# Gates of a product-key expert layer: crossed once with half parked in DRAM, or crossed once for each half

### What is the reference?

```python
def peer_ffn(x, w_q, sub_keys, u, v):
    ...
    experts = jnp.take_along_axis(cand_i.reshape(B, S, PEER_HEADS, n_cand), best_pos, axis=-1)
    gate = jax.nn.softmax(best_s, axis=-1)
    ...
    def one_chunk(args):
        xc, ec, gc = args
        h = jax.nn.gelu(jnp.einsum('ted,td->te', u[ec], xc))
        return jnp.einsum('te,ted->td', gc.astype(h.dtype) * h, v[ec])
```

### What does the change do?

Crossing is done in both windows, each time for 64 of the 128 second keys. The DRAM scratch, the staging copies, the stores, the loads and their waits are gone. `one_hots(v, b)` now counts b from 0 to 63, two rounds of the 32 batches; `firsts` is written in full each time, `seconds` is 64 wide and made in two instructions for the whole batch, a comparison and a product in place with the gates, with `firsts` between them. The crossing writes one bank, and two banks are used in turn. `multiply` reads PSUM in both windows. The one-hots of batches 32 and 33 are made at the end of the first window.

```diff
-RETURNS = 6
-RETURN_LEAD = 4
...
     v.firsts = k.carve(2, BATCH, P)
-    v.seconds = [k.carve(BATCH, NKEYS)]
+    v.seconds = k.carve(2, BATCH, 2 * HALF)
...
@@ TensorE.peer
-        for r in range(HALF - EXTRA, ROUNDS):
+        for s in range(2 * EXTRA):
+            self.expert_down(HALF - EXTRA + s // 2, s % 2)
+            for b in v.batches[s]:
+                self.cross(v, BATCHES + b)
+        for r in range(HALF, ROUNDS):
             for e in range(2):
                 self.expert_down(r, e)
@@ TensorE.cross
-        bank = v.crossings[b % 3]
+        bank = k.banks[6 + b % 2]
         nc.tensor.wait_ge(k.hot.sem, k.hot.at(b + 1))
-        if b >= 3:
-            nc.tensor.wait_ge(k.staged.sem, k.staged.at(b - 2))
+        if b >= 2:
+            nc.tensor.wait_ge(k.multiplied.sem, k.multiplied.at(b - 1))
         for t in range(BATCH):
-            mm = nc.tensor.matmul(bank[:, t, :], v.firsts[:, b % 2, t, :], v.seconds[b % 2][:, t, :], start=True, stop=True)
+            mm = nc.tensor.matmul(bank[:, 2 * HALF * t:2 * HALF * (t + 1)], v.firsts[:, b % 2, t, :], v.seconds[:, b % 2, t, :], start=True, stop=True)
@@ ScalarE.peer
-            for b in v.batches[2 * (r - HALF)]:
-                self.stage_gates(v, b)
...
-        self.store_gates(v, BATCHES - 1)
-        for i in range(2):
-            nc.scalar.wait_ge(k.gates_stored[i].sem, k.gates_stored[i].at(BATCHES // 2))
         self.separate(v, 0)
...
@@ VectorE.peer
                 self.multiply(v, b)
-                if b + 2 < BATCHES:
-                    self.one_hots(v, b + 2)
+                self.one_hots(v, b + 2)
...
                 self.multiply(v, BATCHES + b)
+                if BATCHES + b + 2 < 2 * BATCHES:
+                    self.one_hots(v, BATCHES + b + 2)
@@ VectorE.one_hots
+        match = v.seconds[:, b % 2]
+        nc.vector.tensor_tensor(match, spread(1, 2 * HALF), iota[:, 2 * HALF * half:2 * HALF * (half + 1)].unsqueeze(1).to_broadcast([P, BATCH, 2 * HALF]),
+                                ALU.is_equal).then_inc(k.matched.up())
+        nc.vector.tensor_tensor(v.firsts[:, b % 2], spread(0, P), iota.unsqueeze(1).to_broadcast([P, BATCH, P]), ALU.is_equal)
+        nc.vector.wait_ge(k.matched.sem, k.matched.at(b + 1))
+        hot = nc.vector.tensor_tensor(match, match, spread(2, 2 * HALF), ALU.mult)
         hot.then_inc(k.hot.up())
@@ VectorE.multiply
+        runs = ((0, 0, 2 * HALF),) if half == 0 else ((0, 2 * HALF, 2 * EXTRA), (2 * EXTRA, 0, 2 * HALF - 2 * EXTRA))
+        for first, place, n in runs:
+            rows = v.hidden[:, place:place + n, t0:t0 + BATCH]
+            done = nc.vector.tensor_tensor(rows, gates[:, first:first + n, :], rows, ALU.mult)
```

More of the change, by code:

```diff
@@ L185, in __init__ @@
         self.banks = [psum[:, i * BANK:(i + 1) * BANK] for i in range(8)]
-        self.wide_banks = [psum[:, 2 * i * BANK:2 * (i + 1) * BANK] for i in range(4)]
         self.bank_pairs = [psum[:, 2 * i * BANK:2 * (i + 1) * BANK].rearrange("p (e k) -> p e k", e=2) for i in range(4)]
@@ L262, in __init__ @@
         self.slots_turned, self.slotted = signal("slots_turned"), signal("slotted")
-        self.hot, self.crossed, self.staged = signal("hot"), signal("crossed"), signal("gates_staged")
-        self.gates_stored = [signal(f"gates_stored{i}", 16) for i in range(2)]
-        self.gates_back = [signal(f"gates_back{i}", 16) for i in range(RETURNS)]
+        self.matched, self.hot, self.crossed = signal("matched"), signal("hot"), signal("crossed")
     def begin(self, stage, before):
@@ L1751, in peer @@
                 self.activate(v, r + HALF + EXTRA)
[L1752 to L1781, removed]
     def normed_input_with_keys(self, v, l):
@@ L2474, in one_hots, with spread @@
         k, nc = self.k, self.k.nc
-        t0 = b * BATCH
+        half, t0 = b // BATCHES, b % BATCHES * BATCH
         iota = k.const("iota")
+        def spread(row, n):
+            return v.slots[:, row, t0:t0 + BATCH].unsqueeze(2).to_broadcast([P, BATCH, n])
         if b >= 2:
             nc.vector.wait_ge(k.crossed.sem, k.crossed.at(b - 1))
[L2479 to L2483, removed]
+        match = v.seconds[:, b % 2]
[4 more added lines that the diff above has]
+        hot = nc.vector.tensor_tensor(match, match, spread(2, 2 * HALF), ALU.mult)
         hot.then_inc(k.hot.up())
@@ L2488, in multiply @@
         k, nc = self.k, self.k.nc
-        half, n = b // BATCHES, b % BATCHES
-        t0 = n * BATCH
-        if n == 0:
+        half, t0 = b // BATCHES, b % BATCHES * BATCH
+        gates = k.banks[6 + b % 2].rearrange("p (t n) -> p n t", t=BATCH)
+        if b % BATCHES == 0:
             nc.vector.wait_ge(k.activated.sem, k.activated.at(HALF * (half + 1)))
-        if half == 0:
-            nc.vector.wait_ge(k.crossed.sem, k.crossed.at(n + 1))
-            rows = v.hidden[:, 0:2 * HALF, t0:t0 + BATCH]
-            gates = v.crossings[n % 3][:, :, 0:NKEYS // 2].rearrange("p t n -> p n t")
-            nc.vector.tensor_tensor(rows, gates, rows, ALU.mult).then_inc(k.multiplied.up())
-            return
-        nc.vector.wait_ge(k.gates_back[n % RETURNS].sem, k.gates_back[n % RETURNS].at(n // RETURNS + 1))
-        gates = v.returned[:, n % RETURNS].rearrange("p t n -> p n t")
-        for first, place, count in ((0, 2 * HALF, 2 * EXTRA), (2 * EXTRA, 0, 2 * HALF - 2 * EXTRA)):
-            rows = v.hidden[:, place:place + count, t0:t0 + BATCH]
-            done = nc.vector.tensor_tensor(rows, gates[:, first:first + count, :], rows, ALU.mult)
+        nc.vector.wait_ge(k.crossed.sem, k.crossed.at(b + 1))
+        runs = ((0, 0, 2 * HALF),) if half == 0 else ((0, 2 * HALF, 2 * EXTRA), (2 * EXTRA, 0, 2 * HALF - 2 * EXTRA))
+        for first, place, n in runs:
+            rows = v.hidden[:, place:place + n, t0:t0 + BATCH]
+            done = nc.vector.tensor_tensor(rows, gates[:, first:first + n, :], rows, ALU.mult)
         done.then_inc(k.multiplied.up())
@@ L2854, in build @@
     dram["conv_spread"] = [[bass.AP(lines, c * P * LINE + STEPS * a, [[LINE, 32], [32 * LINE, 4], [1, T + STEPS]]) for a in range(4)] for c in range(DC)]
-    dram["gates"] = nc.dram_tensor("peer_gates", [BATCHES, P, BATCH * NKEYS // 2], F32).ap()
     dram["bias_rows"] = nc.dram_tensor("bias_rows", [P, NH, T], F32).ap()
```

2 lines of the change are left out of this document (removed).

### Where does the old version spend its time?

The page is one execution under the profiler, slowest core; times in us unless marked ns, Lnnn a source line. Parts: engine busy times, 40 slices in busy tenths (PEclk is TensorE's granted clock), DMA queues, the critical chain, the costliest instruction groups (busy, mean ns, idle before and its releaser), DMA issues.

```text
span 4423.4 us, 70553 instructions
## 1 busy us (share of the span) xinstructions
PE 4125.6 (93%) x29950; PEld 3797.9 (86%) x29950; DVE 2885.4 (65%) x4317; ACT 1957.4 (44%) x2492; POOL 184.6 (4%) x219
## 2 busy tenths in 40 slices
PE   7989999899997999979988899899999899889998
PEld 6878888788786888868887899899998799889998
DVE  6666676666754767557645699944855589964664
ACT  4445454454543545445425444334444444334443
POOL 0011000110000000011012000000000000000000
PEclk9989999899999999989988999999999999999999
DMA  5523545245454454423541354445754345345653
GB/s 197 189 102 134 189 173 190 102 143 190 160 184 127 166 187 178 164 87 143 186 152 62 111 182 163 142 172 186 252 193 142 115 172 182 136 157 184 237 201 143
DMA packets 118602, 716.08 MB, mean 162 GB/s; under 512 B 13952, under 2 KB 19728, under 8 KB 37008
## 3 DMA queue, kind: packets, MB, share of 16 engines
q1 hardware_dynamic: 90864, 660.64, 42.1%
q10 hardware_dynamic: 26400, 43.28, 2.8%
q0 software_dynamic: 1024, 7.64, 0.4%
HBM read 690.38 MB, written 21.13 MB: 161 GB/s over the span
## 4 chain that ended last, share of the span: by engine, by line
PE 74%; DVE 15%; ACT 5%; DMA 2%; issue 2%; POOL 1%; ACTq 1%; POOLq 0%; DVEq 0%; SPq 0%
PE psum L697 21%; PE psum L626 13%; PE psum L628 12%; PE psum L627 12%; PE psum L698 10%; DVE slab_low L1839 4%; ACT slab_high L1367 2%; DVE room L2482 2%; DVE room L2479 1%; DMA peer_gates<-room 1%; DVE x L1961 1%; POOL room L2535 1%; DVE room L2503 1%; PE psum L1044 1%; DVE room L2497 1%
## 5 line engine op out<-in xcount | busy, mean ns | idle before, releaser
L1839 DVE TENSOR_TENSOR slab_low<-slab,slab_high 128x2048 fp32r<-128x2048 f32 x622 | 1427.4, 2295 | 848.4 <-ACT slab_high L1367 845.9
L1367 ACT ACTIVATE slab_high<-slab 128x2048 fp32r<-128x2048 f32 x630 | 1186.4, 1883 | 522.5 <-PE psum L698 262.0
L697 PE MATMUL psum<-h_parts,slab_high 128*128 128x512 f32 x2816 | 998.6, 399 | 43.3 <-DVE h_parts L2147 39.7
L626 PE MATMUL psum<-h_parts,slab_high 128*128 128x256 f32 x3136 | 922.6, 294 | 49.1 <-DVE h_parts L2147 21.7
L627 PE MATMUL psum<-h_parts,slab_high 128*128 128x256 f32 x3136 | 903.7, 288 | 0.0
L628 PE MATMUL psum<-h_parts,slab_low 128*128 128x256 f32 x3136 | 902.7, 288 | 0.0
L698 PE MATMUL psum<-h_parts,slab_low 128*128 128x256 f32 x2816 | 790.4, 281 | 0.0
L626 PE MATMUL psum<-hidden_parts,slab_high 128*128 128x256 f32 x2368 | 668.9, 282 | 27.9 <-DVE hidden_parts L2511 15.6
L697 PEld LDWEIGHTS psum<-h_parts,slab_high 128*128 128x128 f32 x2816 | 532.7, 189 | 177.6 <-issue 33.0
L626 PEld LDWEIGHTS psum<-h_parts,slab_high 128*128 128x128 f32 x3136 | 619.2, 197 | 66.5 <-issue 52.4
L628 PE MATMUL psum<-hidden_parts,slab_low 128*128 128x256 f32 x2368 | 663.0, 280 | 0.0
(11 more groups left out here) (320 smaller groups left out, 4132.5 us busy)
## 6 DMA issues: line engine op xcount, KB each, us to landing
slab<-in_up SPq DMA_DIRECT2D x176, 1024.0 KB, 4.8
slab<-in_keys_up SPq DMA_DIRECT2D x128, 1024.0 KB, 4.8
slab<-in_keys_down SPq DMA_DIRECT2D x128, 1024.0 KB, 4.8
slab<-in_down SPq DMA_DIRECT2D x88, 1024.0 KB, 4.8
slab<-in_w_in SPq DMA_DIRECT2D x16, 1024.0 KB, 4.8
slab<-in_wq SPq DMA_DIRECT2D x16, 1024.0 KB, 4.8
peer_gates<-room ACTq DMA_DIRECT2D x64, 256.0 KB, 2.1
room<-peer_gates ACTq DMA_DIRECT2D x64, 256.0 KB, 4.9
```

Source lines behind the costliest of these rows:

```text
L626: nc.tensor.matmul(out, lhs[0], rhs[0], start=first, stop=False, **options)
L697: nc.tensor.matmul(out, lhs[0], rhs, start=first, stop=False, **options)
L1367: nc.scalar.activation(k.high[m % PARTS][:, 0:width], k.slabs[m % RING][:, 0:width], ACT.Copy).then_inc(k.rounded.up())
L1839: nc.vector.tensor_tensor(k.low[m % RING][:, 0:width], k.slabs[m % RING][:, 0:width], k.high[m % PARTS][:, 0:width], ALU.subtract).then_in ...
```

### What were the times without the change?

| | |
|---|---|
| median of three runs | 4424.73 us (4405.17 to 4425.98) |
| the profiled execution: its time / its span | 4424.73 us / 4423.4 us |
| TensorE busy, weight loads busy | 93%, 86% of the span |
| VectorE, ScalarE, GpSimd busy | 65%, 44%, 4% |
| granted TensorE clock, mean | 0.967 of full speed |
| chain that ended last, by engine | PE 74%, DVE 15%, ACT 5%, DMA 2% |
| gates to DRAM / back | 64 stores and 64 loads of 256 KB |

### Faster or slower?

Run time went up by 1.6%.

The changed kernel took 4490.24 us, the median of four runs (4487.17 to 4503.33), against 4422.03 for the kernel before beside it: 1.0164 times as long, 95% interval 1.0144 to 1.0183, 68 us more. Run again in five further rounds it took 4485.47 against 4425.4: 1.0128 (1.0107 to 1.0150), 60 us more. (The ratios come with their intervals and are not the quotients of these medians, which are 1.0154 and 1.0136.) The forecast was 4482, 57 us more. It is slower, clear of noise.

The account below looks back on a forecast made before the run. VectorE was taken to bound the first window, TensorE the second with VectorE close behind. Per layer, cost 60 less gains 24 and 7.5, doubled, put 57 us on 4424.7: 4482, own range 4462 to 4502.

Parts of the forecast that it names:

- VectorE decides the first window before, and cheaper one-hots shorten it: First window: a batch's one-hots fall from 3.18 to 2.33 us on VectorE, gaining 24 us a layer (19 to 29).
- the 22 to 26 that were to show it: Sign for the forecast: layer 0's first window 22 to 26 us shorter, TensorE idle at `hot` only a few us.
- The term for waits: First window: 5 us allowed for VectorE and TensorE, within 2% of each other, waiting in turn.
- A narrow crossing costs as much as a wide one: Both windows, TensorE: a 64-column crossing costs 1.78 us, as one of 128 columns does; lower bound 0.9.
- The wait for stores goes, 5.2 us and 2.3 of clock: First window's end, before down round 0: TensorE's idle time and lower clock mostly go, 7.5 us a layer (5.2 to 8).
- The product out of PSUM costs 0.67 a batch: Second window, VectorE: product with the gates falls from 1.08 to 0.67 us a batch, pieces near 385 and 450 ns.
- Nothing hides the second window's crossings and one-hots, 60 us: Second window: added VectorE and TensorE work is paid in full, 60 us a layer (54 to 74), 5 of it waits.
- The sum: Both layers: 2 x (60 - 24 - 7.5) = 57 us more, 4482 in all; chance 0.6.
- The turn-taking rival: Both windows: equally loaded engines wait at each crossing, 0.5 us a batch beyond the allowance; 121 us more, 4546; chance 0.12.

Follow-up runs that it names:

- the late wait: Kernel before, with ScalarE's wait for the last gate stores moved behind its rounding for down round 0: 4411.07 us against 4419.81 (0.9981).
- The transposed gates: Kernel before, with parked gates stored chunk by token, so VectorE reads them without a 64-element stride: 4429.7 us against 4419.81 (1.0014).
- The kernels with one cut and with both: Changed kernel, in its second window: half the crossing 4477.45 us, first-key one-hots 16 wide 4476.67, both 4424.85; uncut 4490.24 and 4485.47.

### The prediction, point by point, and why it was right or wrong

- **VectorE decides the first window before, and cheaper one-hots shorten it.** Right. With waits of 5 us I had 130.3 us from the first one-hots to the last crossing; it is 127.8, so only 2.4 over TensorE's own 125.3. The gain is 26.6, not 24, and just outside the 22 to 26 that were to show it. The term for waits was the mis-sized one.
- **A narrow crossing costs as much as a wide one.** Right, 109 ns a record. The Trainium skill has a weight load of 128 columns at about 107 ns, whatever its other dimension, in "TensorE: Matmul & The Clock Gate", "LDWEIGHTS (loading the stationary operand)", and the trace agrees; the cycle table by moved columns in its "Back-to-back issue gap", taken alone, would have had this row far lower.
- **The wait for stores goes, 5.2 us and 2.3 of clock.** Right in kind: 5.35 of idle time went. First window and end together had 31.5 forecast and have 34.8 and 32.7, so the end gave 8.2 in layer 0, a little over its 7.5 (5.2 to 8). The reason given for the clock does not hold as it stands, that with a short gap it would stay up because the waits of the first window leave it nearly full. With the late wait the gap was as short, those waits were still there, and the clock behind it was 0.80; it came back in full only in the changed kernel, where those waits are gone too. That the 2.3 came out was partly luck.
- **The product out of PSUM costs 0.67 a batch.** Right: 381 and 444 ns against 385 and 450. The transposed gates show that the rate of before came from the strided read out of SBUF. The Trainium skill has the like in "SBUF — State Buffer", "Specifications (TRN2)": the memory has lines of 16 bytes, full rate needs at least two reads in a line, and each change of line costs. The trace agrees: from 224 to 288 elements a further element costs 1.9 ns with the stride (556 to 680 ns) and 1.0 without (384 to 451). Out of PSUM VectorE read at the same stride without such a loss.
- **Nothing hides the second window's crossings and one-hots, 60 us.** Right: 62.9 and 60.7 in the first trace. The kernels with one cut and with both show that both engines fill it. The clock's fall to 0.97 in this window had no term.
- **The sum.** 57 forecast; 56 and 61.5 in the traces, 60 and 68 by the clock. Gain and cost each came out 1 to 3 us a layer above their terms, and that the two cancel is luck; either alone would still have left the time in the range. The turn-taking rival wanted waits of over 15 us in a window; TensorE's were 1.6 in the first and 2.3 in the second.

### What carries over to other kernels?

Doing a product twice at half its width is not half price twice: the crossings and the wide one-hots did not get cheaper with the columns, so the second pass was paid in full where TensorE had no idle time. Before work is moved to save traffic, look whether an engine on the path waits for that traffic; here one wait of 5 us did, and moving it one place gained 8.7 us where leaving out all the traffic gained 9.2 (12 and 17 in the traces' first windows). Where two engines are of one length, cut each alone and then both: one cut gains little whichever it is, and only the three together show that two engines stand side by side.

### What did the hardware show that I had not expected?

A product of two fp32 tensors on VectorE took 444 ns for 288 elements with one operand read from PSUM at a stride of 64 elements, and 680 ns with it read from SBUF at the same stride; without the stride it took 451 from SBUF. GpSimd's tensor-scalar of 128 elements with one operation took 0.60 us in the median and up to 2.87 beside VectorE's low part of a slab, 0.89 in the mean; VectorE's own tensor-scalar went from 336 to 351 and 366 ns beside GpSimd. TensorE's products of 256 columns, back to back at a granted clock of 1.00, came 355 to 40 us in some stretches and 342 in others, in one and the same execution. Two traces of the changed kernel differ by 8 us in the stages ahead of layer 0, where the program is the same.
